# Attention's product of probabilities and tokens in fp32r terms, from the unmodulated tokens

**Profile.** How to read it: one execution, slowest core, us unless ns; L and a number is a source line. 1 busy time by engine, 2 the same in 40 slices (tenths; PEclk the granted TensorE clock), 3 DMA queues, 4 the chain that set the end, 5 groups by cost and what they waited for, 6 DMA issues and landing times.

```text
span 271.9 us, 3662 instructions; the slowest of 8 cores (268.9 to 271.9 us)
## 1 busy us (share of the span) xinstructions
PE 177.1 (65%) x1418; PEld 94.1 (35%) x1418; DVE 125.3 (46%) x318; ACT 60.6 (22%) x143; POOL 54.4 (20%) x63
## 2 busy tenths in 40 slices
PE   0059599989999989999997844234743333333434
PEld 0005366866675975566222332011110000001012
DVE  0442641656365052211362199369944444554472
ACT  1633711284222142111052400021100000000012
POOL 2010400504200100000010057702762327000000
PEclk9999959999999999999999965555555555555557
DMA  6999999999999999999999999999999999999980
GB/s 152 308 334 347 334 339 339 346 337 337 342 310 354 330 370 337 321 336 337 294 333 339 337 357 337 345 342 341 346 329 328 347 305 324 347 335 350 329 316 27
DMA packets 13122, 87.81 MB, mean 323 GB/s; under 512 B 1889, under 2 KB 2305, under 8 KB 4914
## 3 DMA queue, kind: packets, MB, share of 16 engines
q1 hardware_dynamic: 7746, 52.46, 57.6%
q0 software_dynamic: 5072, 34.08, 37.0%
q10 hardware_dynamic: 288, 1.05, 1.3%
HBM read 87.45 MB, written 0.13 MB: 322 GB/s over the span
## 4 chain that ended last, share of the span: by engine, by line
PE 43%; DMA 36%; DVE 12%; issue 3%; POOL 2%; ACT 2%; another core or an unknown queue 1%; SPq 1%; DVEq 0%; POOLq 0%; ACTq 0%
DMA place<-in_uv,ab 14%; DMA place<-in_uv,expert 11%; DMA ada<-in_all 10%; PE PB L1179 6%; PE PB L978 6%; PE PB L1049 5%; PE PB L1050 4%; PE PB L1051 4%; PE PB L1227 3%; PE PB L1111 2%; PE PB L1006 2%; PE PB L1269 2%; DVE i L854 1%; PE PB L1190 1%; PE PB L1204 1%
## 5 line engine op out<-in xcount | busy, mean ns | idle before, releaser
L1269 PE MATMUL PB<-place,bias 128*32 128x256 f32 x256 | 34.5, 631 | 50.9 <-DVE bias L934 47.9
L941 DVE CUSTOM_DVE_ANT_0 place<-place,kT 128x1024 f32<-128x1024 f32 x32 | 39.2, 1225 | 34.8 <-DMA place<-in_uv,expert 33.4
L442 POOL DMA_INDIRECT place<-in_uv,expert x30 | 31.1, 1037 | 44.5 <-PE PB L1269 20.3
L978 PE MATMUL PB<-ada,cS 128*32 128x512 f32 x160 | 23.5, 671 | 20.5 <-DMA ada<-in_all 20.5
L1269 PEld LDWEIGHTS PB<-place,bias 128*32 128x32 f32 x256 | 7.9, 141 | 77.0 <-issue 76.8
L1049 PE MATMUL PB<-h_hi,wk_hi 128*128 128x512 f32 (+1 forms) x64 | 24.4, 382 | 1.0 <-DVE h_lo L657 1.0
L1050 PE MATMUL PB<-h_lo,wk_hi 128*128 128x512 f32 (+1 forms) x64 | 23.6, 368 | 0.0
L1051 PE MATMUL PB<-h_hi,wk_lo 128*128 128x512 f32 (+1 forms) x64 | 23.6, 368 | 0.0
L607 ACT ACTIVATE gelu<-dots 128x1 f32<-128x1 f32 x32 | 6.5, 203 | 74.8 <-DVE dots L941 72.1
L1011 PE MATMUL PB<-ada,cS 128*32 128x128 f32 x128 | 10.5, 376 | 15.1 <-issue 9.0
L1179 PE MATMUL PB<-place 128*128 128x384 f32 (+1 forms) x64 | 17.7, 435 | 0.0
(11 more groups left out here) (191 smaller groups left out, 233.6 us busy)
## 6 DMA issues: line engine op xcount, KB each, us to landing
ada<-in_all SPq DMA_DIRECT2D x23, 1024.0 KB, 14.4
place<-in_all SPq DMA_DIRECT2D x6, 2048.0 KB, 20.2
place<-in_all SPq DMA_DIRECT2D x12, 512.0 KB, 20.3
place<-in_all SPq DMA_DIRECT2D x1, 4096.0 KB, 18.5
place<-in_all SPq DMA_DIRECT2D x4, 1024.0 KB, 17.9
place<-in_all ACTq DMA_DIRECT2D x2, 512.0 KB, 9.0
ada<-in_all SPq DMA_DIRECT2D x1, 512.0 KB
ada<-in_all POOLq DMA_DIRECT2D x2, 256.0 KB, 37.4
```

The lines of the kernel that those rows point to most:

```text
L442: nc.gpsimd.indirect_dma_start(out=gather_buffer(s % GBUF), out_offset=None, in_=uv_d[:, :], in_offset=bass.IndirectOffsetOnAxis(ap=expert ...
L941: v.tensor_tensor_reduce(products, gather_buffer(s % GBUF)[:, 0:D], h2, 1.0, 0.0, ALU.mult, ALU.add, accum_out=dots[:, s:s + 1]).then_inc( ...
L978: last = mm(PB[bank][groups[g], :], cS[:, c, :], ada[:, n % RING, g, :], start=(half == 0), stop=(half == 1))
L1269: last = mm(PB[4][groups[g], 0:T], wS[:, s % 4, :], gather_buffer(s % GBUF)[:, D + T * g:D + T * (g + 1)], start=(s == 0), stop=(s == SLOT ...
```

**Timings so far.**

- time before, median of 3 runs: 274.8 us (273.81 to 275.74)
- the profiled execution: span of the slowest core, 2: 271.9 us
- spans of the eight cores in it: 268.9 to 271.9 us
- TensorE busy / VectorE / ScalarE / GpSimd: 65% / 46% / 22% / 20%
- bytes moved by DMA on that core: 87.81 MB, mean 323 GB/s
- of them loads of weights and tokens (hardware queue q1) / gathers (q0): 52.46 MB / 34.08 MB
- the old product (line 1179), busy: 17.7 us in 64 matmuls
- chain that ended last: TensorE 43%, DMA 36%, VectorE 12%

**Task.**

```python
h_lat = modulate(rmsnorm(x_lat, g_norm[l, 0]), sh1, sc1)      # x^ * (g * (1 + scale)) + shift
h_ctx = modulate(rmsnorm(x_ctx, g_norm[l, 0]), csh1, csc1)
qa, ka, va, qd, kd, vd = split_projection(h_lat @ w_in[l])
qa_c, ka_c, va_c, qd_c, kd_c, vd_c = split_projection(h_ctx @ w_in[l])
qd = apply_rope(qd, cos, sin)
kd = apply_rope(kd, cos, sin)
out_a = neighbourhood_attention(qa, ka, va, ka_c, va_c, na_rel_bias[l])
out_d = diff_attention_latent(qd, kd, vd, kd_c, vd_c, lam)    # (softmax0 - lam * softmax1) @ v
out_d = rmsnorm(out_d, diff_subln[l]) * (1.0 - lambda_init)
y = merge_heads(out_a, out_d, w_out[l])
x_lat_new = x_lat + gt1 * rmsnorm(y, g_norm[l, 1])
h2 = modulate(rmsnorm(x_lat_new, g_norm[l, 2]), sh2, sc2)
x_lat_new = x_lat_new + gt2 * rmsnorm(peer_ffn(h2, peer_wq[l], peer_keys[l], peer_u[l], peer_v[l]), g_norm[l, 3])
```

**Patch.** The product takes the normalised tokens before modulation (`xN`, which already lies the right way) and not the modulated ones turned back. ScalarE writes their leading part in fp32r (`x_hi`, over `hT`), VectorE the rest (`x_lo`, over `xN`); the turned probabilities are split likewise (`PT_hi`, `PT_lo`). Each chunk is three terms, hi times hi, hi times lo and lo times hi, with the context tiles (0 and 1) and the latent tiles (2 and 3) in separate banks. The scales enter on the output: each bank is multiplied by its own column of `g1c`. The shifts enter as shift times the sum of the probabilities, which matmuls with ones leave in two banks (0 and 1). VectorE adds up the pieces in `PHT`, which moves to the place of the keys. The scores of the third group move ahead of the last block of keys, and the adaLN block of SC2 is split around the last turn of probabilities.

```diff
@@ -133,18 +133,21 @@
             h_hi = on("h_hi", [P, NC, LC], f32r, early)
             h_lo = on("h_lo", [P, NC, LC], f32r, early)
         place13 = on("place13", [P, 2 * NC * D])
+        with ExitStack() as early:
+            PT_hi = on("PT_hi", [P, TILES, 3 * P], f32r, early)
         place2 = on("place2", [P, NC * D])
+        with ExitStack() as early:
+            x_lo = on("x_lo", [P, TILES, D], f32r, early)
+            x_hi = on("x_hi", [P, NC, TILES * P], f32r, early)
         place5 = on("place5", [P, 2 * TILES * D])
         wk = place13[:, 0:NC * D].rearrange("p (u c n) -> p u c n", u=UNITS, c=4)
         wo = place13[:, 0:NC * D].rearrange("p (c n) -> p c n", c=NC)
         wv = place13[:, NC * D:].rearrange("p (c n) -> p c n", c=NC)
         wqa = place2[:, :].rearrange("p (c n) -> p c n", c=NC)
         xN = place5[:, 0:TILES * D].rearrange("p (a n) -> p a n", a=TILES)
-        hN = xN
         hT = place5[:, TILES * D:].rearrange("p (c t) -> p c t", c=NC)
         wq = [p[:, :].rearrange("p (c n) -> p c n", c=NC // 2) for p in (place2, place5)]
 
-        PHT = place5[:, TILES * D:TILES * D + NC * 3 * P].rearrange("p (c n) -> p c n", c=NC)
         keys = place13[:, NC * D:NC * D + 2 * PH * NK].rearrange("p (r n) -> p r n", n=NK)
         ada = on("ada", [P, RING, 4, ADA_N])
 
@@ -167,15 +171,20 @@
         gg1 = on("gg1", [P, D])
         with ExitStack() as early:
             wk_hi = on("wk_hi", [P, KRING, 4, P], f32r, early)
+        with ExitStack() as early:
+            on("under_g2m", [P, D], f32, early)
+            PT_lo = on("PT_lo", [P, (3 * TILES - 2) * P], f32r, early)
         g2m = on("g2m", [P, D])
         sh2 = on("sh2", [P, D])
         gg2 = on("gg2", [P, T])
 
 
-        kT = on("kT", [P, 4, LC])
+        k_all = on("k_all", [P, 4 * LC + 4 * NA_TILES * P])
+        kT = k_all[:, 0:4 * LC].rearrange("p (b n) -> p b n", b=4)
         yg, h2 = (kT[:, 2 * k:2 * k + 2, :].rearrange("p a n -> p (a n)") for k in range(2))
         x1, ypS = yg, h2
-        kTn = on("kTn", [P, 4, NA_TILES * P])
+        kTn = k_all[:, 4 * LC:].rearrange("p (b n) -> p b n", b=4)
+        PHT = k_all[:, 0:NC * 3 * P].rearrange("p (c n) -> p c n", c=NC)
         in_keys = kTn[:, :, :].rearrange("p a n -> p (a n)")
         ktmp = in_keys[:, 0:4 * T].rearrange("p (k n) -> p k n", k=4)
         attn = in_keys[:, 0:2 * P]
@@ -189,7 +198,6 @@
         qtmp = place2[:, 0:2 * T].rearrange("p (k n) -> p k n", k=2)
         Qz = place2[:, D:2 * D].rearrange("p (m b n) -> p m b n", m=4, b=2)
         E = place2[:, 2 * D:4 * D].rearrange("p (u n) -> p u n", u=4)
-        PT = place2[:, 0:TILES * 3 * P].rearrange("p (a n) -> p a n", a=TILES)
 
         qN = sh2[:, 0:4 * P]
         qTp = sh2[:, 4 * P:].rearrange("p (j n) -> p j n", j=4)
...
@@ -362,7 +370,7 @@
             load_ada(2 * SH2, 2 * SH2 + 2)
             sp.wait_ge(pT_done, 3)
             load_wq(1)
-            sp.wait_ge(ph_done, NC)
+            sp.wait_ge(ph_done, 2 * NC)
             load_wq(0)
 
             sp.wait_ge(att_done, 1)
@@ -523,11 +531,6 @@
                     if b < 2:
                         key_weights_hi(12 + 2 * b, 14 + 2 * b)
 
-            def copy_h(first, last):
-                for t in range(first, last):
-                    act.wait_ge(hN_done, 2 * t + 1)
-                    nc.scalar.copy(hN[:, t, 0:512], PB[5][:, :]).then_inc(hN_copied[0], 1)
-
             def exps(u):
                 n = LC if u < 2 else NKEYS
                 act.wait_ge(max_ready, u + 1)
@@ -540,18 +543,24 @@
             copy_kn(0, 2)
             exps(0)
             exps(1)
-            copy_kn(2, 4)
-            copy_h(0, 2)
+            act.wait_ge(q_done, 1)
+            for t in range(TILES):
+                nc.scalar.copy(x_hi[:, :, t * P:(t + 1) * P], xN[:, t, :].rearrange("p (c n) -> p c n", c=NC)
+                               ).then_inc(x_hi_ready, 1)
+            copy_kn(2, 3)
             exps(2)
+            copy_kn(3, 4)
             exps(3)
-            copy_h(2, TILES)
             for k, (lo, tiles) in enumerate(((0, 4), (P, 3), (2 * P, 3))):
                 act.wait_ge(pT_done, k + 1)
-                nc.scalar.copy(PT[:, 0:tiles, lo:lo + P],
+                nc.scalar.copy(PT_hi[:, 0:tiles, lo:lo + P],
                                PB[k][:, 0:tiles * P].rearrange("p (a q) -> p a q", a=tiles)).then_inc(pT_copied, 1)
-            for c in range(1, NC, 2):
-                act.wait_ge(ph_done, c + 1)
-                nc.scalar.copy(PHT[:, c, :], PB[4 + (c + 1) % 4][:, 0:3 * P]).then_inc(ph_copied[1], 1)
+            act.wait_ge(psum_done, 2)
+            for c in range(NC):
+                nc.scalar.activation(PHT[:, c, :], PB[0][:, 0:3 * P], ACT.Copy, scale=shift(c, 0)
+                                     ).then_inc(shifts_ready, 1)
+            act.wait_ge(bc_done, SC2 - GT1 + 1)
+            nc.scalar.copy(g2m[:, 0:512], PB[late_bank(SC2)[1]][:, :]).then_inc(late_ready, 1)
 
             act.wait_ge(att_done, 1)
             nc.scalar.activation(PB[3][:, 0:P], PB[0][:, 0:P], ACT.Square, scale=stat[:, S_RINV:S_RINV + 1],
@@ -668,6 +677,7 @@
             dve.wait_ge(cst_loaded, 16)
 
             pairs = cst[:, C_LAM:C_END].rearrange("p (a b) -> p a b", a=2)
+            v.tensor_copy(ones[:, :], cst[:, C_ALL:C_ALL + 1].to_broadcast([P, 2]))
             v.tensor_tensor(lam[:, 2:4], pairs[:, :, 0], pairs[:, :, 1], ALU.mult).then_inc(lam_ready, 1)
 
             def modulate(half):
@@ -775,25 +785,56 @@
 
             late(GT1)
             ada_rows(GT1 + 1, late_bank(GT1)[0])
+
+            def tokens_left(first, last):
+                for t in range(first, last):
+                    dve.wait_ge(x_hi_ready, t + 1)
+                    v.tensor_tensor(x_lo[:, t, :].rearrange("p (c n) -> p c n", c=NC), xN[:, t, :].rearrange("p (c n) -> p c n", c=NC),
+                                    x_hi[:, :, t * P:(t + 1) * P].bitcast(f32), ALU.subtract).then_inc(rest_ready, 1)
+
+            tokens_left(0, 3)
+            maximum(2)
+            tokens_left(3, 4)
             late(GT1 + 1)
-            def copy_h(first, last):
-                for t in range(first, last):
-                    dve.wait_ge(hN_done, 2 * t + 2)
-                    v.tensor_copy(hN[:, t, 512:], PB[6][:, :]).then_inc(hN_copied[1], 1)
-
-            copy_h(0, 1)
-            maximum(2)
-            copy_h(1, 2)
             maximum(3)
-            copy_h(2, TILES)
+
+            def probs_left(k, lo, tiles):
+                dve.wait_ge(pT_copied, k + 1)
+                for t in range(tiles):
+                    ins = v.tensor_tensor(PT_lo[:, 3 * P * t + lo:3 * P * t + lo + P], PB[k][:, t * P:(t + 1) * P],
+                                          PT_hi[:, t, lo:lo + P].bitcast(f32), ALU.subtract)
+                ins.then_inc(rest_ready, 1)
+
+            probs_left(0, 0, 4)
+            probs_left(1, P, 3)
             dve.wait_ge(exp_done, 4)
             own.link(v.reciprocal(stat[:, S_RINV + 2:S_RINV + 4], stat[:, S_RSUM + 2:S_RSUM + 4]))
 
+            probs_left(2, 2 * P, 3)
             ada_rows(SC2, late_bank(SC2)[0])
-            late(SC2)
-            for c in range(0, NC, 2):
-                dve.wait_ge(ph_done, c + 1)
-                v.tensor_copy(PHT[:, c, :], PB[4 + (c + 1) % 4][:, 0:3 * P]).then_inc(ph_copied[0], 1)
+
+
+            def part(c, bank, scalar):
+
+                return v.scalar_tensor_tensor(PHT[:, c, :], PB[bank][:, 0:3 * P], scalar, PHT[:, c, :],
+                                              ALU.mult, ALU.add)
+
+            def shifts(c):
+                dve.wait_ge(psum_done, 2)
+                dve.wait_ge(shifts_ready, c + 1)
+                own.add(part(c, 1, shift(c, 1)))
+
+            shifts(0)
+            shifts(1)
+            for c in range(NC):
+                dve.wait_ge(ph_done, 2 * c + 1)
+                own.wait()
+                own.add(part(c, 4 + 2 * (c % 2), g1c[:, c, 1:2]))
+                if c + 2 < NC:
+                    shifts(c + 2)
+                dve.wait_ge(ph_done, 2 * c + 2)
+                own.wait()
+                part(c, 5 + 2 * (c % 2), g1c[:, c, 0:1]).then_inc(ph_copied, 1)
 
 
             dve.wait_ge(attsq_done, 1)
@@ -968,9 +1009,9 @@
             groups = [slice(NQ * g, NQ * (g + 1)) for g in range(REP)]
             pe.wait_ge(cst_loaded, 16)
 
-            def ada_block(b, bank):
-
-                for half in range(2):
+            def ada_block(b, bank, halves=(0, 1)):
+
+                for half in halves:
                     n = 2 * b + half
                     pe.wait_ge(ada_loaded[n % RING], 16 * (n // RING + 1))
                     for g in range(4):
@@ -1091,17 +1132,6 @@
                ).then_inc(lam_dot, 1)
             for u in range(4, 8):
                 keys_unit(u)
-
-            def turn_h(first, last_n):
-
-                for n in range(first, last_n):
-                    if n >= 2:
```

(62 more changed lines are left out.)

**Estimate beforehand.** TensorE's chain through the old product and full DMA engines until the last gather were taken as bounds. Indices 3 to 4 us earlier, little at the end, 0.7 us at most from the queues: 274.2 us, range 271.8 to 276.2.

**Outcome.** The kernel needs nearly the same time, 0.49% less.

| kernel | median of its runs | median of the kernel before beside it | ratio, 95% interval |
|---|---|---|---|
| with the change | 274.03 us (20 runs) | 275.3 us (20 runs) | 0.9951 (0.9936 to 0.9967) |
| with the change, measured again | 274.04 us (12 runs) | 273.76 us (23 runs) | 1.0012 (0.9991 to 1.0033) |

The forecast was 274.2 us, within 1% of before. The changed kernel took the same 274.0 us both times; it was the level of the kernel before beside it that moved. So the change makes no difference that stands a second measurement.

A forecast was written before the change was run, and what follows sets the result against it.

The forecast's parts named there:

- strongest way to the other side: Old product's stage: VectorE's passes and waits take 2.6 us a chunk, stage ends 4 us late, loads run dry; 278 us.
- Turning back goes, the product starts about 4 us earlier: TensorE before the product: 32 turns of tokens go, 0.87 us for eight, so 3.5 us, plus waits on their copies.
- Splitting tokens and probabilities falls mostly into idle time: Around the product: the splitting into two parts falls mostly into idle time of ScalarE and VectorE; no size given.
- A chunk takes 1.8 to 2.1 us on TensorE, and three passes of VectorE 1.7 to 2.0 us: In the product: these times per chunk, against 2.16 us before, so VectorE paces it as much as TensorE.
- as long as before: Product of six chunks: takes as long as the old one, which cost 12.95 us.
- the sum forecast: Attention to indices: product starts about 4 us earlier, lasts as before, first expert indices come 3 to 4 us earlier.
- The first expert indices come 3 to 4 us earlier: After attention, ahead of the gathers: the product's earlier start is carried to the first expert indices, 3 to 4 us.
- Little of that at the end: Kernel's end: little gain, as no byte goes and gathers asked for earlier wait behind the same bytes; likeliest 274.2 us.
- The 0.6 us that the forecast did take off: DMA queues, 128 to 137 us: 311 GB/s against 336 and 343 leaves something to gain, 0.7 us at most.
- the lower clock holds the end: Rival in a follow-up, TensorE's wait for late adaLN blocks: kept warm, time falls 2 us or more; no chance given.
- the chain of engines up to the indices sets the end: Path theory, follow-up rival: the engine chain up to the expert indices sets the end, loads only a wait; no chance given.

**Why the prediction was right about the time and wrong about the path to it.**

The prediction said that TensorE's work around attention would shrink by some 4 us and that hardly any of it would reach the end, since the DMA engines are full throughout and no byte goes: 274.2 us against 274.8. Measured were 274.03 us, at a ratio of 0.9951 (0.9936 to 0.9967) to the kernel before, and in a second set 274.04 us at 1.0012 (0.9991 to 1.0033). That the two figures lie 0.2 us apart is partly luck: the median of the kernel before moved between 273.5 and 275.3 us from one set of runs to the next.

**The cause of the outcome: the transfers set the end of both kernels, and the attention's lead finds no gap in them.** In the kernels as they are, the DMA share is 0.99 to 1.00 both from 4 to 160 us and from 160 to 255 us, averaged over the eight cores, at 335 to 338 GB/s a core. 87.8 MB at 338 GB/s are 260 us; with some 3 us before the first transfers and 6 to 7 us of work behind the last gather on the chain that makes 269 to 270, against measured spans of the slowest core of 271.5 to 272.3 us. The Trainium skill, page "DMA: Bandwidth & Descriptors", section "Where 436 GB/s comes from", puts the limit of HBM at about 358 GB/s for a core; the trace agrees with a little less, 335 to 338 GB/s over these long stretches.

**That it is the transfers was shown by taking bytes away.** With 4.2 MB less to load, the kernel with the change took 269.46 us and the kernel before 273.15 us: there the change is worth 3.7 us, out of 4.6 us by which its attention ended sooner. By 148 us the cut kernel with the change had moved 1.4 MB a core more than the other, which is 4 us of transfer. With all bytes both kernels had moved the same 48.7 to 48.8 MB by then, and the change is worth nothing that repeats.

**It was shown the other way round too.** With the column sums of the changed kernel made six times over (40 more matmuls) the attention ended 0.9 and 2.4 us later than in the two traces of the kernel before, TensorE stopped for 2.1 to 3.8 us behind it, and the first gather was issued at 163.2 us. There the loads did run out: the DMA share fell to 0.32 on one core from 164 to 168 us, 0.82 in the mean of eight from 160 to 168, against 0.99 before. By 184 us a core had moved 1.3 to 1.6 MB less than in the kernel before, which is 3.8 to 4.7 us, and the kernel took 278.92 us, 4.4 us more. This is the second half of what the prediction named as its strongest way to the other side, a late stage and loads that run dry before the first gather, at 278 us; the first half, VectorE's passes at 2.6 us a chunk, did not come.

**Why the kernel before stood just at the edge.** SyncE issues the last 11.5 MB of loads only when the attention has ended. In the two kernels with fewer bytes, where the queue ran dry ahead of that point (share 0.00 from 118 to 121 us on one core), the time was 148 to 149 us after the attention's end. The kernel before takes 149 to 150 us after it (273.5 less 123.3 in one trace; in the other 273.8 less 124.8, if its span of 271.9 us has the same 1.9 us around it as the changed kernel's); the kernel with the change takes 153 (274.0 less 121.5 or 120.8). So before, both limits lay within 1 or 2 us of each other, the gate of the attention's end and the bytes; the change moved the gate and left the bytes. That both limits had so nearly the same size is worked out from these sums; no run moved the gate alone by small steps without another disturbance.

**The steps, one by one.**

- Turning back goes, the product starts about 4 us earlier: too large. On the median of eight cores the column sums start 3.0 us earlier and the product itself 1.7 us.
- Splitting tokens and probabilities falls mostly into idle time: not for the last group of probabilities. Its split by VectorE lies on the chain of waits ahead of the column sums, 2.1 us on the slowest core of the changed kernel, a step that the kernel before does not have:

```profile
97.12 0.48 ACT PT_hi L556
97.63 1.41 DVE PT_lo L804 x7
...
99.21 0.70 DVE PT_lo L804 x3
...
100.04 0.41 PE PB L1201
```

- A chunk takes 1.8 to 2.1 us on TensorE, and three passes of VectorE 1.7 to 2.0 us: right, 1.92 us and 3 times 0.617 us, which is 1.85. But "as long as before" did not follow from it: the product took 15.9 to 16.6 us instead of 17.9.
- So the attention's end came 2.5 to 3.3 us earlier, a little under the sum forecast: the head start was smaller and the product shorter.
- "The first expert indices come 3 to 4 us earlier": wrong, in sign. The first gather was issued 1.8 to 3.2 us later (159.2 us against 156.1 and 157.4). The step that failed was to carry a lead through the stages between attention and indices unchanged. The last adaLN block of the second shift lies in the same full queue and landed at 138 to 140 us on six of eight cores; TensorE reached it earlier, waited, and its granted clock fell (0.71 in the stretch from 140 to 146 us on one core, 1.00 before the change). The query product then took 8.81 us there instead of 7.12, and the last adaLN half 1.94 us instead of about 1.0. The Trainium skill, page "TensorE: Matmul & The Clock Gate", Part 1, says that the clock has two levels, full and half, set by how busy the array has been; the trace agrees, with 0.50 where TensorE waits most, and the values between are stretches that hold both.
- "Little of that at the end": right, and for the reason given. The later indices cost next to nothing, but they left no slack: from 160 to 164 us, just behind the first gather, the mean share of the eight cores is 0.94 and 0.87 with the change, against 0.99 and 0.97 before, at most 0.5 us of transfer. With TensorE kept busy through the wait the clock was 1.00 and the first gather came at 157.3 us, 2 us sooner, and the time was 275.01 us, 1.0019 (1.0000 to 1.0037) of the kernel before.
- The 0.6 us that the forecast did take off came from 311 GB/s between 128 and 137 us, said to leave 0.7 us at most (against 336 GB/s; against 343 it is 0.8). That rate was core 2's alone. The eight cores averaged 342 GB/s there, and 346 in a second trace, so there was no such gap to fill.

**The rivals.** That the lower clock holds the end is excluded by the run just told, in which the clock stayed up and the time did not fall. That the chain of engines up to the indices sets the end is excluded by its timing in the kernels with all bytes: the first gather came at 156.1 and 157.4 us before, at 159.3 and 159.2 with the change, at 157.3 with TensorE kept busy, and at 158.4 with one of the four tiles of tokens left out of the old product, while the times were 273.5 to 275.3 us before and 274.0, 275.0 and 274.4 in the others: they do not follow it. Only at 163.2 us, where the loads had run out, did a later first gather go with a longer time. The last of these runs is no test of a lead: its product was 5.1 us shorter, but a stop of TensorE took about half of that or more before the attention's end, and it measured 1.0006 (0.9991 to 1.0022).

**What stays open.** The first measurement's 0.5% has no cause that the traces show, and the second set takes it away. In the run with 40 more matmuls it is not settled how much of the gaps in the queue came from the later attention, how much from the stop of TensorE and how much from the half clock behind it.

**What to carry to other kernels.**

When the DMA engines are full from the first microsecond to the last gather, work taken from an engine is worth only the time for which the queue would otherwise run dry; compute that as bytes over rate beside each gate of the issuing queue, and expect a lead to come back as a wait for the next load, with a lower clock behind it. To see whether transfers hide such a change, run both kernels with fewer bytes (here the difference went from nothing to 3.7 us), and compare the bytes that each has moved by a given time. Take stage times and rates over all cores (a gap of 25 GB/s on one core was none in the mean of eight), and measure a difference of half a per cent twice before looking for its cause.

**What the runs showed of the hardware.**

- An fp32r matmul of 384 columns moved TensorE on by 0.17 to 0.18 us at full clock, where the fp32 product took 2.16 us for 1280 columns, or 0.65 us for 384. Three terms of it, with the passes of VectorE beside them, cost 1.92 us.
- TensorE can stop with no wait that the profile shows: 1.0 and 0.7 us on one core in each trace of the changed kernel, 1.1 to 4.2 us on all eight with the old product shortened by 5.1 us, 2.1 to 3.8 us on all eight with 40 more matmuls ahead of the column sums, none in two traces of the kernel before. All 18 stops end 1.1 to 1.5 us after a packet of 16 KB of instructions has come in over the same full DMA engines. So a late instruction stream fits every one of them; no run changed it alone.
- With the new product running, the DMA engines moved 322 GB/s a core from 106 to 124 us, and 326 in a second trace, against 334 in the kernel before, at nearly the same share (0.96 to 0.97). That is 0.2 MB at most; by 148 us the kernels had moved the same.
